# Eleven weight places, activation from the gate's end, and an expert's rows laid eight partitions apart, in a layer with a mixture of experts

### What does this kernel compute?

```python
def _hier_moe(h, w_rg, b_rg, w_re, b_re, w_gate, w_up, w_down):
    b, t, d = h.shape                                   # 640 tokens in all, d = 1024
    xt = h.reshape(-1, d)
    g_prob = softmax(xt @ w_rg + b_rg)                  # 4 groups
    g_top, g_idx = lax.top_k(g_prob, 1)
    e_logits = (xt @ w_re + b_re).reshape(-1, 4, 8)     # 8 experts in each
    e_sel = take_along_axis(e_logits, g_idx[:, :, None], axis=1)[:, 0]
    e_top, e_idx = lax.top_k(softmax(e_sel), 2)
    e_w = e_top / sum(e_top) * g_top
    gates = ...                                         # (640, 32), two nonzero per token
    out = zeros_like(xt)
    for e in range(32):                                 # w_gate, w_up: 1024 x 256; w_down: 256 x 1024
        he = silu(xt @ w_gate[e]) * (xt @ w_up[e])
        out = out + gates[:, e:e + 1] * (he @ w_down[e])
    return out
```

### Which lines change?

- There are 11 weight places instead of 10. The room for the eleventh comes from keeping one buffer instead of two each for the gathered rows `xg`, their transpose `xT` and the result `ys`. Transfer n goes into place n % 11.
- The last block of the output projection (`P4`) goes through its weights in another order, k = 0, 1, 6, 7, then 2, 3, then 4, 5, and signals after each group, since `wo` lies where places 6, 7 and 8 are. Transfers 6, 9, 7, 8 and 5 are issued during and just after it, transfer 10 once the first gather has landed.
- Gate and up of a pair go to two banks of PSUM, and the Silu on the gate's half starts when the gate's product is done. Three of the eight transposes of the next pair's rows stand behind the transposes of the hidden values, and ScalarE copies these ahead of the next pair's `xT`.
- In pair 0 the further round's gate product stands between the halves of the main round's up product.
- Row n of an expert lies on partition 8 * (n % 8) + n // 8 of its 64, before on 4 * (n % 8) + n // 8 % 4 + 32 * (n // 32).
- In the further rounds (left out of the diff) the banks and buffers follow suit. Filler matmuls around the two index tables number 4 and 14, before 9 and 9.

```diff
--- before.py
+++ after.py
@@ -49,7 +49,8 @@
 PAIRS = E // 2
 PAD = 4096
 LOOPED = (PAIRS - 6) // 2
-PLACES = 10
+PLACES = 11
+FREED = ((0, 1, 6, 7), (2, 3), (4, 5))
 ADDED = 3
 PADW = HALF + TP + HALF + TS + HALF
 CONVW = PADW - 2 * HALF
@@ -116,7 +117,7 @@
     t[:, C_LO] = p % 32
 
     n = np.arange(ROWS)
-    t[:, C_IOTA + 4 * (n % 8) + n // 8 % 4 + 32 * (n // 32)] = n
+    t[:, C_IOTA + 8 * (n % 8) + n // 8] = n
     return t
 
 
@@ -346,31 +347,29 @@
 
 
         slots = [part(arena, n * SLOT, 2, 3, KD * FE) for n in (1, 0, 2)]
-        pieces = [slots[n // 3][:, :, n % 3, :] for n in range(PLACES - 1)] + [x[:, 0:4, :].rearrange("p (j a) d -> p j (a d)", j=2)]
-        ys_more = x[:, 4, :]
-        ys = part(MB, 0, 2, D)
-        he = part(MB, 2 * D, 2, FE)
-        heT = part(MB, 2 * D + 2 * FE, 2, KF, P)
-        xT = part(MB, 3 * D, 2, KD, P)
-        xg = part(MB, 6 * D, 2, D)
-        xg_more = part(MB, 5 * D, D)
-
-        ys_last = ys[:, 1, :]
+        pieces = [slots[n // 3][:, :, n % 3, :] for n in range(9)]
+        pieces += [x[:, 0:4, :].rearrange("p (j a) d -> p j (a d)", j=2), part(MB, 4 * D, 2, KD * FE)]
+        xg_more = ys_more = x[:, 4, :]
+        ys = MB[:, 0:D]
+        he = part(MB, D, 2, FE)
+        heT = part(MB, D + 2 * FE, 2, KF, P)
+        xT = part(MB, 2 * D, KD, P)
+        xg = MB[:, 3 * D:4 * D]
+        xT_first = part(MB, 0, KD, P)
         assert PAIRS % 2 == 0
-        gg2 = part(arena, 0, 2, D)
+        gg2 = part(arena, 2 * D, 2, D)
 
 
...
@@ -562,19 +561,21 @@
                 sp.wait_ge(h2_ready, b + 1)
                 sp.dma_start(h2_d[b * P:(b + 1) * P, :], h2[:, b % 2, :]).then_inc(h2_st[b % 2], 16)
                 sp.dma_start(out_rows(b), x[:, b, :]).then_inc(x_st, 16)
+            sp.wait_ge(p_half, 1)
+            load(6)
+            sp.wait_ge(x_st, 16 * (NT - 1))
+            load(9)
+            sp.wait_ge(p_half, 2)
+            load(7)
             landed(sp, f"P{NT - 1}")
-            for n in range(6, 8):
-                load(n)
+            load(8)
             sp.wait_ge(h2_ready, NT)
             sp.dma_start(out_rows(NT - 1), x[:, NT - 1, :]).then_inc(x_st, 16)
-
-            for s in range(2):
-                sp.wait_ge(xg_in[s], 16)
-            for n in (5, 8):
-                load(n)
-
-            sp.wait_ge(x_st, 16 * NT)
-            load(9)
+            load(5)
+
+
+            sp.wait_ge(xg_in[0], 16)
+            load(10)
 
             sp.wait_ge(cnt_ready, 2)
...
@@ -680,10 +681,10 @@
             gp.wait_ge(table_ready, 1)
             gp.wait_ge(h2_st[0], 16 * 3)
             gp.wait_ge(h2_st[1], 16 * 2)
-            for s in range(2):
-                gather(xg[:, s, :], idg[:, 0, s:s + 1], xg_in[s])
+            gather(xg, idg[:, 0, 0:1], xg_in[0])
             gp.wait_ge(cnt_ready, 1)
             gp.wait_ge(table_ready, 2)
+            gp.wait_ge(x_st, 16 * NT)
             gp.sem_inc(r_free, 1)
 
 
@@ -723,18 +724,16 @@
                     gather(xg_more, idg[:, 1, pair:pair + 1], r_xg)
                 if pair == 0:
                     gp.wait_ge(e_tr, 1)
-                    gather(xg[:, 0, :], idg[:, 0, 2:3], xg_in[0])
-                    gp.wait_ge(e_tr, 2)
-                    gather(xg[:, 1, :], idg[:, 0, 3:4], xg_in[1])
-                elif 1 < pair < PAIRS - 2:
-                    gp.wait_ge(e_tr, pair + 1)
-                    gather(xg[:, s, :], idg[:, 0, pair + 2:pair + 3], xg_in[s])
-                if pair:
+                    gather(xg, idg[:, 0, 1:2], xg_in[1])
+                else:
                     more_rounds(pair, n)
+                if pair < PAIRS - 2:
+                    gp.wait_ge(e_tr, pair + 2)
+                    gather(xg, idg[:, 0, pair + 2:pair + 3], xg_in[s])
                 if pair == PAIRS - 1:
                     return
                 gp.wait_ge(e_ys, pair + 1)
-                scatter(ys[:, s, :], ids[:, 0, pair:pair + 1], y_st[s])
+                scatter(ys, ids[:, 0, pair:pair + 1], y_st[s])
                 if pair == 3:
                     gp.wait_ge(wsel_ready, 1)
...
@@ -983,7 +982,7 @@
 
                     half = h2T[1].rearrange("p k t -> p (k t)")[:, 0:512]
                     landed(act, "rt1")
-                    act.wait_ge(p_half, 1)
+                    act.wait_ge(p_half, 3)
                     act.activation(half, pp(name)[:, 0:512], ACT.Square, accum_out=stat[:, 0, b:b + 1]).then_inc(pss, 1)
                     landed(act, name)
...
@@ -1032,56 +1031,60 @@
 
             def first_pair(n):
 
+                act.wait_ge(wsel_ready, 1)
+                act.wait_ge(e_gate, 1)
+                act.activation(he[:, 0, :], ps[:, 0, 0:FE], ACT.Silu).then_inc(e_silu, 1)
                 with act.If(n > 0):
                     act.wait_ge(r_tr, 1)
-                    columns_out(xT[:, 0], ps[:, 6:8, :], D).then_inc(r_xT, 1)
+                    columns_out(xT_first, ps[:, 6:8, :], D).then_inc(r_xT, 1)
...
             def expert_pair(pair, s, last=False, first=False):
                 n = act.value_load(extra[0:1, bass.ds(pair, 1)], min_val=0, max_val=ROUNDS - 1)
-                act.wait_ge(e_gu, pair + 1)
-                act.activation(he[:, s, :], ps[:, s, 0:FE], ACT.Silu).then_inc(e_silu, 1)
                 if first:
                     first_pair(n)
                     return
+                act.wait_ge(e_gate, pair + 1)
+                act.activation(he[:, s, :], ps[:, s, 0:FE], ACT.Silu).then_inc(e_silu, 1)
                 with act.If(n > 0):
...
                         act.wait_ge(r_ht, at)
                         columns_out(heT[:, 1 - s], ps[:, 1 - s:2 - s, :], FE).then_inc(r_hT, 1)
+                act.wait_ge(e_ht, pair + 1)
+                columns_out(heT[:, s], ps[:, s:s + 1, :], FE).then_inc(e_hT, 1)
                 if not last:
                     act.wait_ge(e_tr, pair + 2)
-                    columns_out(xT[:, 1 - s], ps[:, 6:8, :], D).then_inc(e_xT, 1)
-                act.wait_ge(e_ht, pair + 1)
-                columns_out(heT[:, s], ps[:, s:s + 1, :], FE).then_inc(e_hT, 1)
...
@@ -1492,7 +1498,8 @@
             def expert_pair(pair, s, stored, last=False, first=False):
                 n = dve.value_load(extra[0:1, bass.ds(pair, 1)], min_val=0, max_val=ROUNDS - 1)
                 dve.wait_ge(e_silu, pair + 1)
-                dve.tensor_tensor(he[:, s, :], he[:, s, :], ps[:, s, FE:2 * FE], ALU.mult).then_inc(e_h, 1)
+                dve.wait_ge(e_gu, pair + 1)
+                dve.tensor_tensor(he[:, s, :], he[:, s, :], ps[:, 1 - s, FE:2 * FE], ALU.mult).then_inc(e_h, 1)
                 if first:
                     first_pair(n)
...
@@ -1828,8 +1836,8 @@
                 name = f"P{b}"
                 for n, (k, half) in enumerate(steps):
                     last = mm(pp(name)[:, half * 512:(half + 1) * 512], mixT[:, k, b * P:(b + 1) * P],
-                              wo[:, k, half * 512:(half + 1) * 512], start=k == 0, stop=k == KD - 1)
-                    if b == NT - 1 and n == KD - 1:
+                              wo[:, k, half * 512:(half + 1) * 512], start=k == 0, stop=k == (FREED[-1][-1] if b == NT - 1 else KD - 1))
+                    if b == NT - 1 and n in (2 * len(FREED[0]) - 1, 2 * (KD - len(FREED[-1])) - 1, 2 * KD - len(FREED[-1]) - 1):
                         last.then_inc(p_half, 1)
                 return last
 
@@ -1892,7 +1900,8 @@
                         if b < NT - 1:
                             last = output(b, [(k, half) for k in range(KD) for half in range(2)])
                         else:
-                            last = output(b, [(k, half) for half in range(2) for k in range(KD)])
+                            early = [(k, half) for k in (*FREED[0], *FREED[1]) for half in range(2)]
+                            last = output(b, early + [(k, half) for half in range(2) for k in FREED[2]])
                 elif kind == "ht":
                     begin(pe, name)
...
@@ -1936,33 +1945,44 @@
                             last = mm(pp(f"table{n}")[j * ROWS:(j + 1) * ROWS, 0:2 * PAIRS], place1[:, c, b, :], number[:, c, b, :, j::2],
                                       start=c == b == 0, stop=c == 1 and b == NT - 1)
                 done(last, f"table{n}")
-                keep_busy(9, idle)
+                keep_busy(4 if n == 0 else 14, idle)
...
 
+            def some_to_columns(src, first, count):
+                for k in range(first, first + count):
+                    last = turn(ps[:, 6 + k // 4, (k % 4) * P:(k % 4 + 1) * P], src[:, k::KD])
+                return last
+
             def rows_to_columns(src, inc, half_done=None):
-                for k in range(KD):
-                    if half_done is not None and k == KD // 2:
-                        last.then_inc(half_done, 1)
-                    last = turn(ps[:, 6 + k // 4, (k % 4) * P:(k % 4 + 1) * P], src[:, k::KD])
-                last.then_inc(inc, 1)
-
-            def gate_up(s, first, src, gate, both_done, by_halves=False):
-
```

(147 more changed lines are left out.)

### What does the profiler show before the change?

One profiled execution on the slowest core, in us unless ns is written; L12 is line 12 of the kernel. 1 busy time (PEld: TensorE's weight loads), 2 busy tenths in 40 slices (PEclk: granted clock), 3 DMA queues, 4 the chain that ended last, 5 costly groups with the idle time before them and its releaser, 6 DMA issues.

```text
span 668.6 us, 9881 instructions
## 1 busy us (share of the span) xinstructions
PE 589.4 (88%) x3973; PEld 351.1 (53%) x3973; DVE 265.9 (40%) x494; ACT 152.9 (23%) x316; POOL 56.0 (8%) x79
## 2 busy tenths in 40 slices
PE   0899999999999999999999989989998997777874
PEld 0766565655855455554444676454554554444431
DVE  1513999999444324420533462110111100000156
ACT  3311000011234445532222441121111111110152
POOL 6000000100000000000000011111221121110001
PEclk9999999999799899999999999999999999999997
DMA  9999956000003974006412548999999999999788
GB/s 328 346 370 395 411 216 252 3 12 1 1 1 140 403 293 180 1 0 249 191 77 86 219 162 347 420 424 424 424 422 424 424 421 425 423 424 426 328 343 257
DMA packets 48648, 178.79 MB, mean 267 GB/s; under 512 B 5444, under 2 KB 11941, under 8 KB 36298
## 3 DMA queue, kind: packets, MB, share of 16 engines
q1 hardware_dynamic: 41296, 164.31, 61.3%
q0 software_dynamic: 6016, 12.10, 5.4%
q10 hardware_dynamic: 1274, 1.52, 0.6%
HBM read 163.31 MB, written 21.78 MB: 277 GB/s over the span
## 4 chain that ended last, share of the span: by engine, by line
PE 67%; DMA 17%; issue 4%; ACT 3%; PEld 3%; SPq 2%; DVE 2%; ACTq 1%; PEldq 0%; DVEq 0%; POOLq 0%
PE ps L1963 12%; PE ps L1576 12%; DMA arena<-in_w_down 11%; PE ps L1830 10%; PE ps L1979 7%; PE ps L1581 5%; PE ps L1577 3%; PE ps L1789 3%; PE ps L1822 3%; DMA arena<-in_w_ada 2%; PE ps L1594 2%; DMA x<-in_x_sample 2%; DMA arena<-y_d 2%; PE ps L1776 2%; PE ps L1793 2%
## 5 line engine op out<-in xcount | busy, mean ns | idle before, releaser
L1963 PE MATMUL ps<-arena 128*64 128x256 f32 x992 | 111.2, 380 | 12.1 <-DMA arena<-in_w_up 5.6
L1576 PE MATMUL ps<-arena 128*128 128x512 f32 x200 | 103.1, 597 | 0.8 <-issue 0.6
L1963 PEld LDWEIGHTS ps<-arena 128*64 128x64 f32 x992 | 72.9, 137 | 53.6 <-issue 14.4
L1190 DVE SCALAR_TENSOR_TENSOR arena<-arena 128x655 f32<-128x655 f32 x116 | 94.8, 897 | 0.4 <-issue 0.2
L1979 PE MATMUL ps<-arena 128*64 128x512 f32 x256 | 58.5, 598 | 16.1 <-ACT arena L1030 11.7
L1830 PE MATMUL ps<-arena 128*128 128x512 f32 x160 | 69.7, 594 | 1.9 <-DVE arena L1308 1.0
L1581 PE MATMUL ps<-cst,arena 128*128 128x128 f32 (+2 forms) x349 | 52.3, 299 | 20.0 <-DVE arena L1129 17.6
L1577 PEld LDWEIGHTS ps<-arena 128*128 128x128 f32 x200 | 38.0, 190 | 47.8 <-issue 47.8
L1581 PEld LDWEIGHTS ps<-cst,arena 128*128 128x128 f32 (+2 forms) x349 | 44.9, 181 | 30.3 <-issue 27.5
L1830 PEld LDWEIGHTS ps<-arena 128*128 128x128 f32 x160 | 30.0, 190 | 38.1 <-issue 37.0
L1495 DVE TENSOR_TENSOR arena<-arena,ps 128x256 f32<-128x256 f32 x16 | 6.7, 421 | 108.6 <-ACT arena L1059 108.6
(11 more groups left out here) (284 smaller groups left out, 598.2 us busy)
## 6 DMA issues: line engine op xcount, KB each, us to landing
arena<-in_w_up SPq DMA_DIRECT2D x15, 2048.0 KB, 30.1
arena<-in_w_down SPq DMA_DIRECT2D x15, 2048.0 KB, 26.6
arena<-in_w_gate SPq DMA_DIRECT2D x14, 2048.0 KB, 26.2
arena<-in_w_ada SPq DMA_DIRECT2D x12, 2048.0 KB, 14.0
y_d<-arena SPq DMA_DIRECT2D x1, 5120.0 KB, 29.3
arena<-y_d SPq DMA_DIRECT2D x10, 512.0 KB, 9.1
arena<-in_w_out SPq DMA_DIRECT2D x1, 4096.0 KB, 13.7
arena<-ada_d SPq DMA_DIRECT2D x8, 512.0 KB, 7.2
```

What stands on the lines that cost most here:

```text
L1190: ins = dve.scalar_tensor_tensor(dst, src, w, dst, ALU.mult, ALU.add)
L1576: mm(pp(name)[:, 0:TS], lhs(k), rhs_s(k), start=k == 0, stop=k == steps - 1)
L1963: last = mm(ps[a:a + ROWS, s, n * FE:(n + 1) * FE], src[:, k, a:a + ROWS], w[:, j, k * FE:(k + 1) * FE], start=k == 0, stop=k == KD - 1)
```

### How fast was the old version?

| | us |
|---|---|
| median of 3 runs | 668.96 (668.07 to 669.53) |
| the profiled execution's own time | 670.55 |
| span of its profile | 668.6 |
| busy: TensorE, VectorE, ScalarE, GpSimd | 589.4, 265.9, 152.9, 56.0 |
| chain that ended last, TensorE and DMA | 67%, 17% of the span |

### What was predicted before the run?

The prediction took the sixteen DMA engines to be the limit from about 403 to 636 us; 9.4 us from earlier weight loads plus 2.6 us from evener rows made 12 us, so 657 us, between 652 and 663.

### What happened to the run time?

New time over old: 1.007, so slower.

Median of 20 runs of each: 668.71 us before, 673.40 us after. The ratio after to before is 1.007 (95% interval 1.0051 to 1.0089): slower by 3.4 to 6.0 us, where 12 us faster was forecast. The profiled execution after took 673.9 us, with a span of 672.1 us; that of the kernel before took 670.55 us, with a span of 668.6 us.

What follows compares the result with a forecast made beforehand.

Steps and rivals of the forecast that it cites:

- the rows eight apart would even the engines out and gain 2.6 us: Gathers and scatters: rows laid eight partitions apart should even them out over the DMA engines, worth 2.6 us.
- the DMA engines are the limit from 403 to 636 us: Expert stretch: the sixteen engines move 423 GB/s at full share; a weight load moved ahead is worth up to 4.95 us.
- the early loads and the eleventh place are worth 9.4 us: By about 428 us: 13 loads in place of 11.1, 1.9 loads more, worth 9.4 us.
- the single gather buffer could hold TensorE past 16 us per pair: Expert pairs: late gathers and the single scatter buffer starve the DMA of places, 673 us; strongest way to a slower kernel.
- The activation that starts at the gate's end: Expert pairs: shortens TensorE's wait for the hidden columns, but off the path once the DMA is the limit.
- the stage behind the last weights stays: Behind 636 us, where the last load lands: this stage was forecast to stay as it is.

### Why was the prediction wrong?

**The main cause.** The kernel is slower because row n of an expert lies on partition 8 * (n % 8) + n // 8, which crowds the gathers and scatters on half of the DMA engines, and the weights wait for those. A gather or a scatter moves whole rows of 4 KB. The trace does not name the engine of a row; the runs fit four neighbouring partitions to an engine, 8 * (p // 64) + p // 4 % 8. By that rule the first 32 rows of every expert, on partitions 0 to 3, 8 to 11, 16 to 19 and so on, fall on four of the eight engines of its half; the other four get only what an expert has beyond 32 rows, and the experts here have 22 to 66. The fullest engine carries 109 rows in pairs 1 to 14, against 78 with the old places. That line alone put into the kernel before took it from 668.7 to 679.9 us (ratio 1.019, 1.0147 to 1.0233), and that line alone taken out of the change gave 663.3 us (ratio to before 0.9925, 0.988 to 0.997). The Trainium skill, page "DMA: Bandwidth & Descriptors", section "The descriptor swizzle", gives for a 128-partition transfer engine = 8 * (partition >> 6) + ((partition >> 2) & 7), the same rule. The runs agree with it for indirect gathers and scatters. From the landing of load 13 to that of load 47 (weight transfers 13 and 47 of the 48, counted from 0) the eight kernels took 191.0 to 193.7 us with 78 to 81 rows on the fullest engine by the rule, 195.3 and 195.6 us with 97, and 201.2 to 203.1 us with 109 to 112. The last two layouts tried were built after the rule was found and went as it says: rows eight apart yet even over the engines took 662.1 us, rows in blocks of four on every other engine 674.2 us, against 666.6 us of the kernel before. Whether the limit is the engine itself or something else that the same partitions share is open, since a layout that crowds one crowds the other.

**That the rows eight apart would even the engines out and gain 2.6 us: this step failed.** The prediction saw that the last weights land while the mean DMA share falls, so that some engines end late, and took the new places for a cure without asking which engine serves which partition. By the rule the old places send row n to engine n % 8 of its half, which is even to within one row for each expert. The change spread rows over partitions and crowded them on engines. It cost 11.2 us on the kernel before (interval 10 to 16 us), where 2.6 us gained were forecast. The kernel before has 10.4 us between the first and the last of the sixteen parts of the last weight transfer but one; the change made that 22.6 us, and no layout tried brought it under 8.9 us.

**That the DMA engines are the limit from 403 to 636 us: held.** The runs say more exactly that the fullest engine is the limit. In the changed kernel the mean share is 0.51 to 0.61 from 616 to 632 us, which looks like an idle DMA. Yet the parts of load 43, the up weights of pair 14, land from 590.0 to 615.6 us, 25.6 us apart, and TensorE waits for the last, and then for the next gate and up weights. The last line is the same up product in the kernel before:

```profile
615.66 5.14 PE L1977 MATMUL ps<-arena 128*64 128x256 f32 x32 [2.65 <-DMA arena<-in_w_up]
...
626.59 3.67 PE L1977 MATMUL ps<-arena 128*64 128x256 f32 x32 [0.56 <-DMA arena<-in_w_gate]
631.40 3.67 PE L1977 MATMUL ps<-arena 128*64 128x256 f32 x32 [1.14 <-DMA arena<-in_w_up]
```

```profile
614.53 3.67 PE L1963 MATMUL ps<-arena 128*64 128x256 f32 x32 [1.12 <-DMA arena<-in_w_up]
```

**That the early loads and the eleventh place are worth 9.4 us: right in kind, too large.** With the places of the rows put back the change is 5.0 us faster than the kernel before (0.9925 of 668.7 us), and with rows eight apart yet even over the engines 4.3 us (0.9936 of 666.6 us). On equal places of the rows the rest of the change gained 6.8 us with row n on partition n (674.2 to 667.5 us) and 6.5 us with rows eight apart (679.9 to 673.4 us). The count of loads was right: 13 had landed by 428 us in the changed kernel, and the eleventh of the kernel before landed at 428.3 us. The price was not. The forecast priced a load at 4.95 us, its time in a full queue. Load 11 was issued at 410.06 us into a queue with little in it and had landed at 417.3 us, 7.2 us later, so a load that starts alone is dearer than one that follows another. Load 13 starts nearly alone too, and there part of the lead goes: the changed kernel leads by 10.4 us at load 12, counted from load 3, and by 6.8 us at load 13, since load 13 lands 8.4 us behind load 12, in the kernel before 4.8 us. With even rows the lead at load 13 is 6.7 us (118.3 us from load 3 to load 13, against 125.0 us before), with the old rows 3.3 us (121.7 us). Up to load 47 it goes from 6.7 to 4.6 us with even rows and from 3.3 to 3.8 us with the old ones.

What goes with the smaller lead is a slower pair 0. Load 11 waits for the gate product of its further round, which now stands ahead of half of the up product, and in the kernel with the old rows TensorE first waited 2.03 us for that round's rows, then 64 matmuls took 8.81 us at a granted clock of 0.86 over 400 to 412 us (a share of full speed, 2.4 GHz, with 1.2 GHz as the lower level), where they took 7.13 us in the changed kernel at a clock of 1.00:

```profile
407.16 1.16 PE L1589 MATMUL ps<-cst,x 128*128 128x128 f32 x8 [2.03 <-DMA x<-h_d,idg]
408.24 8.81 PE L1977 MATMUL ps<-arena 128*64 128x256 f32 x64
```

The five traces of the change go together in this. With the old rows, with row n on partition n and with blocks of four the wait ahead was 2.03 to 2.31 us, the clock 0.86, and the lead at load 13 was 3.3 to 3.8 us; with no wait (the change) and with one of 1.15 us (even rows) the clock stayed at 1.00 and the lead was 6.8 and 6.7 us. No run was aimed at it, so it is not shown that the wait brought the clock down. That the 9.4 us fell short through the price of a lone load and this slower pair is inferred, and no run parts the one from the other.

**That the single gather buffer could hold TensorE past 16 us per pair: it did not.** TensorE waited once for gathered rows after pair 0, 2.6 us for those of pair 3, and GpSimd issued that gather at 438.14 us, after it had waited for the further round's scatter (427.80 to 435.70 us) to land. The forecast gave 673 us for this case, and 673.4 us was measured; that is luck, since the run with the old places of the rows has the same single buffers and took 663.3 us. The activation that starts at the gate's end, with the hidden columns ahead of the next rows, did shorten TensorE's pair while weights were at hand: two pairs in a row started 12.13 us apart (478.54 and 490.67 us), against 13.05 us before (480.75 and 493.80 us). As forecast, that was off the path, since the weights set the pace later on.

**That the stage behind the last weights stays: held, as far as the runs can tell.** It took 34.6 us in the profile after, 32.6 us before, which is 2.0 of the 3.5 us by which the two spans differ. Over the eight kernels it took 32.6 to 34.6 us, and neither the places of the rows nor the rest of the change sorts them; no run was aimed at it.

### What carries over to other kernels?

Ask of a gather or scatter with gaps in its rows which DMA engine each live row falls on, not how evenly the rows lie over the partitions, and lay the rows out so that every short prefix of them is even over the engines. When a stream of weights is the limit, the most loaded engine sets the pace: a mean DMA share of half, beside an engine that waits for a transfer, is a sign of imbalance, and the spread between the landings of the sixteen parts of one transfer shows it directly. Work put ahead of a saturated stretch is worth what it has left at the stretch's end, so follow the lead from one transfer to the next before it is booked.

### What did the hardware show that was not expected?

Gathers and scatters are only about a tenth of the bytes there (queue q0, 10.65 MB of 104.25 MB from 380 to 660 us in the changed kernel), yet where they fall moved the time of the whole by 1.9%. 31 rows more on the fullest engine (109 in place of 78) lengthened the stretch from load 13 to load 47 by 9.6 us on the kernel before and 12.0 us on the change, 0.31 to 0.39 us for each row gathered and scattered. An estimate gives about the same: one engine's sixteenth of 423 GB/s is 26.4 GB/s, and a row gathered and scattered is twice 4 KB, so 0.31 us. 19 rows more (97) cost less than that, 4.0 and 4.2 us, 0.21 to 0.22 us each.

TensorE was slower too behind a wait for weights. After the wait of 2.65 us that ended at 615.66 us the granted clock was 0.67 from 616 to 620 us, and 32 matmuls that elsewhere took 3.67 us took 5.14 us. The next gate product still waited 0.56 us for its weights, so the slower matmuls were made up there.
